# Raw products ahead of the norm, a rotation by copies, and moved modulation tiles in a two-block transformer kernel

### Which function is being tuned?

```python
h = rmsnorm(x, norm1_w) * (1 + sc1) + sh1
u = h @ w_in                      # pool, conv u/b/c, q, k, v, 3 x 1024 gate logits
q = apply_partial_rope(rmsnorm(q, q_norm_w), cos, sin)      # k likewise, 8 heads of 64, 16 rotated
merged = gates[0] * (y_pool @ p_pool) + gates[1] * (y_conv @ p_conv) + gates[2] * (y_attn @ p_attn)
x = x + g1 * (merged @ w_out)
h2 = rmsnorm(x, norm2_w) * (1 + sc2) + sh2
x = x + g2 * ((silu(h2 @ w_gate) * (h2 @ w_up)) @ w_down)   # width 2816
```

### Which lines change?

1. **Raw start.** In block 2 the first RAW = 4 units (q0 to q3) multiply x times the gain, without norm and shift, held in hH and hL, which become PLAIN = 258 columns wide with the shift behind. ACT (`part_raw`) and DVE (`rest_raw`) make these parts during the down products before. ss1 comes behind the first unit. `side_by_side` and the `kept_busy` calls of this place go. ACT takes the raw products to SBUF (`take_raw`), DVE multiplies them by rstd (`scale_raw`), and ACT adds the shift (`raw_squares`). The normed h replaces hH in place, chunk by chunk behind unit 3's reads (`raw_read`). z has a buffer `zs` of eight chunks.
2. **Rotation.** The four rotp products per layer are gone, and their constants. For each of the four pairs POOL issues four copies of 8 rows by 512 from qk2 to `swapped`, ahead of the pooling in its order; the sign moves to the table. SQUARES_AT, REFINE_AT and ROTATE_AT are one step later. On the first entry the norm of x itself is spread over steps 10 to 17.
3. **Gate stage.** AHEAD is 6; ss2 stands behind gt0; `plain_taken` has one operation fewer (a column of half the shift is a product column now); the orders of ACT and DVE are written anew for the six.
4. **Modulation tiles.** Per layer of block 1 there are 18, two more behind down tiles; in layer 0 of block 2 behind gate 4 and 9 and ten gu tiles, none behind down tiles. `modulation` is called when the first down product of a layer is evacuated.
5. **Last down product.** Its chunks are three 256-column matmuls, so its sum lies in one half of the bank; `gather` comes ahead of the evacuations.
6. **Start and end.** The first tile is loaded in two halves and the positions behind it; feed(1) comes within the low parts of h; of the angle steps only step 0 comes before feed(2); 34 instead of 40 `kept_busy` matmuls. out is stored in five parts, the last two of 128 KB.

```diff
-AHEAD = 4
+AHEAD = 6
+RAW = 4
...
+ADA_FIRST = [("up", j) for j in (3, 5, 7, 9, 11, 13, 15)] + [("down", j) for j in (0, 2, 3, 5, 6, 8, 9, 11, 12, 13, 14)]
...
-    (2, 0): [("gate", 4), ("gate", 9)] + [("gu", j) for j in (4, 7, 10, 13, 16, 19, 21)]
-    + [("down", j) for j in (0, 2, 3, 5, 6, 8, 9)],
+    (1, 0): ADA_FIRST,
+    (1, 1): ADA_FIRST,
+    (2, 0): [("gate", 4), ("gate", 9)] + [("gu", j) for j in (4, 6, 8, 10, 12, 14, 16, 18, 20, 21)],
...
-SQUARES_AT = {3: 0, 5: 1, 7: 2, 9: 3}
-REFINE_AT = {4: 0, 6: 1, 8: 2, 10: 3}
-ROTATE_AT = {6: 0, 8: 1, 10: 2, 12: 3}
+SQUARES_AT = {4: 0, 6: 1, 8: 2, 10: 3}
+REFINE_AT = {5: 0, 7: 1, 9: 2, 11: 3}
+ROTATE_AT = {7: 0, 9: 1, 11: 2, 13: 3}
+NORMED_AT = {10 + c: c for c in range(KC)}
...
-    out = ["ss1"]
+    out = []
     for i, u in enumerate(STEPS2):
         out += [f"{u}{t}" for t in range(TT)] if u in ("v0", "v1") else [u]
+        out += ["ss1"] if i == 0 else []
         if i in SQUARES_AT:
             out.append(f"ssp{SQUARES_AT[i]}")
-        if i in ROTATE_AT:
-            out.append(f"rotp{ROTATE_AT[i]}")
     out += ["pw0", "pw1"]
     for i in range(NH2 + 2):
         for k in gates_at(i):
             out += [f"g{HEAD_ORDER[k]}"]
     for kind, n in MIX_STEPS:
         out += [f"g{n}"] if kind == "gate" else [f"{m}{n}" for m in MIXERS]
-    out += [f"wo{n}" for n in range(KC)] + ["ss2"]
+    out += [f"wo{n}" for n in range(KC)]
     for n in range(F2):
-        out += [f"gt{n}", f"up{n}"]
+        out += [f"gt{n}", "ss2", f"up{n}"] if n == 0 else [f"gt{n}", f"up{n}"]
...
+                        if n < KC - 1:
+                            last = wide_product(a, w, both[:, k, :], k == 0, k == kf - 1)
+                        else:
+                            last = split_product(a[:, 0:S], w, (both[:, k, 0:S], both[:, k, S:2 * S]), k == 0, k == kf - 1)
...
+            def project_raw(i, name, L):
+
+                wh, wl = blocks(next_unit())
+                a = open_acc(name)
+                for c in range(KC):
+                    if i == 0:
+                        pe.wait_ge(raw_low, L * (KC + 1) + (c + 2))
+                    last = split_product(a[:, 0:PLAIN], (wh[:, c, :], wl[:, c, :]), (hH[:, c, :], hL[:, c, :]),
+                                         c == 0, c == KC - 1)
+                    if i == RAW - 1 and c < KC - 1:
+                        last.then_inc(raw_read, 1)
+                last.then_inc(acc_full, 1)
...
-                kept_busy(2)
-                sum_squares("ss1", norm2(L, 0))
-                kept_busy(10 if L == 0 else 14)
-                project_side_by_side(STEPS2[:SIDE], normed(H2), hs)
...
+                    elif i < RAW:
+                        project_raw(i, u, L)
+                        if i == 0:
+                            sum_squares("ss1", norm2(L, 0))
+                    else:
+                        project(u, hs, ready=normed(H2) if i == RAW else None)
...
+            def rest_raw(n, L):
+
+                if n == 0:
+                    shift = modall[:, L, 0:KC].unsqueeze(2).to_broadcast([P, KC, PLAIN - S])
+                    dve.wait_ge(raw_high, L * (KC + 1) + 1)
+                    TTN(hL[:, :, S:PLAIN], shift, hH[:, :, S:PLAIN].bitcast(F32), ALU.subtract).then_inc(raw_low, 1)
+                dve.wait_ge(raw_high, L * (KC + 1) + (n + 2))
+                STT(hL[:, n, 0:S], x[:, n, :], raw_gain(L, n), hH[:, n, 0:S].bitcast(F32), ALU.mult, ALU.subtract)\
+                    .then_inc(raw_low, 1)
...
+                take_raw(0)
                 root(A2, "ss1", L)
+                feed(1 + SPLIT)
...
+                round_h(L * (2 * KC) + H2, lambda c: modall[:, L, c:c + 1], lambda c: zs[:, c, :], None, released)
+                feed(3 + SPLIT)
+                take_raw(RAW - 1)
+                feed(4 + SPLIT)
+                raw_squares(0)
...
+                feed(60 + 3 + SPLIT)
+                opened(0)
+                feed(60 + 4 + SPLIT)
+                opened(1)
+                pair_high(0)
+                feed(60 + 5 + SPLIT)
+                opened(2)
+                pair_high(1)
+                feed(60 + 6 + SPLIT)
+                pair_high(2)
...
+                        if c == KC - 3:
+                            feed(1)
+                    dve.wait_ge(pos_in, 16 * 2)
+                    link(nc.vector.tensor_copy(posf, nv[:].bitcast(I32)))
+                    angle(0)
                     feed(2)
-                    for step in range(5, 10):
+                    for step in range(1, 10):
                         angle(step)
...
+                pair = lambda v: v.unsqueeze(1).to_broadcast([P, 2, S])
+
+                def scale_raw(b):
+
+                    for k in (2 * b, 2 * b + 1):
+                        dve.wait_ge(acc_drained[A2.bank(STEPS2[k])], A2.drained(STEPS2[k], L))
+                    both = raw[:, 2 * b:2 * b + 2, :]
+                    TTN(both, both, pair(rstd), ALU.mult).then_inc(raw_scaled, 1)
+
+                feed(SPLIT)
                 root(A2, "ss1", L, L * Y2N + (Y2 + 1))
-                gain = fgains[:, 1, :] if L == 0 else mods[:, 0, :]
-                norm_out(lambda c: gain[:, c:c + 1], lambda c: mod[:, c:c + 1], L * (2 * KC) + H2)
+                for c in range(KC):
+                    STT(zs[:, c, :], x[:, c, :], raw_gain(L, c), rstd, ALU.mult, ALU.mult).then_inc(h_pre, 1)
+                feed(1 + SPLIT)
+                scale_raw(0)
+                feed(2 + SPLIT)
+                for c in range(KC):
+                    dve.wait_ge(hh_ready, L * (2 * KC) + H2 + (c + 1))
+                    STT(hL[:, c, 0:S], zs[:, c, :], mod[:, c:c + 1], hH[:, c, 0:S].bitcast(F32), ALU.add, ALU.subtract)\
+                        .then_inc(h_ready, 1)
+                feed(3 + SPLIT)
+                scale_raw(1)
...
+                        dve.wait_ge(swapped_in[b % 2], 16 * 4 * (L * 2 + b // 2 + 1))
+                        link(TTN(tss[:], swapped[b % 2], pair(trig[:, 1, 3, :]), ALU.mult))
...
+                plain_taken("gt0", 0, L)
+                norm_out(lambda c: mods[:, 1, c:c + 1], lambda c: mod[:, 24 + c:25 + c], L * (2 * KC) + (H2 + KC),
+                         (lambda: feed(60 + 1 + SPLIT), lambda: taken_and_fed("up0", 1)))
+                taken_and_fed("gt1", 2)
+                taken_and_fed("up1", 3)
+                pair_of(0)
+                feed(60 + 5 + SPLIT)
+                pair_low(0)
+                plain_taken("gt2", 4, L)
+                plain_taken("up2", 5, L)
+                pair_of(1)
+                pair_low(1)
+                feed(60 + 6 + SPLIT)
+                pair_of(2)
+                pair_low(2)
...
+                for b in range(4):
+                    pool.wait_ge(qn2_ready, L * 4 + (b + 1))
+                    if b >= 2:
+                        pool.wait_ge(qk2_ready, L * 4 + (b - 1))
+                    for at in (0, 64):
+                        for to, row in ((at, at + 8), (at + 8, at)):
+                            pool.dma_start(swapped[b % 2][to:to + 8], qk2[row:row + 8, 2 * b:2 * b + 2, :]).then_inc(swapped_in[b % 2], 16)
                 pool.wait_ge(pad_ready, L + 1)
```

266 lines of the change are left out of this document (142 added, 124 removed).

### What does the profiler show before the change?

How to read it: one execution, slowest core, us unless ns; L and a number is a source line. 1 busy time by engine, 2 the same in 40 slices (tenths; PEclk the granted TensorE clock), 3 DMA queues, 4 the chain that set the end, 5 groups by cost and what they waited for, 6 DMA issues and landing times.

```text
span 1469.3 us, 27367 instructions
## 1 busy us (share of the span) xinstructions
PE 1450.8 (99%) x11112; PEld 1371.4 (93%) x11112; DVE 1118.5 (76%) x2023; ACT 805.2 (55%) x1428; POOL 70.0 (5%) x76
## 2 busy tenths in 40 slices
PE   9999999999999999999999999999999999999999
PEld 9998999889989999888999998999889999999987
DVE  7888787886888787887886688778878657876654
ACT  6585777444575677434555455444454554654442
POOL 0000000000000000000030220000003003000000
PEclk9999999999999999999999999999999999999999
DMA  9332487884233477883545454767844445455551
GB/s 332 152 138 84 174 296 280 328 309 163 108 140 126 158 285 275 323 306 144 183 162 198 179 188 155 257 251 267 341 173 144 172 144 179 166 174 198 174 198 60
DMA packets 43132, 296.96 MB, mean 202 GB/s; under 512 B 5248, under 2 KB 6016, under 8 KB 7552
## 3 DMA queue, kind: packets, MB, share of 16 engines
q1 hardware_dynamic: 42592, 295.20, 55.4%
q10 hardware_dynamic: 416, 0.02, 0.0%
HBM read 293.62 MB, written 1.05 MB: 201 GB/s over the span
## 4 chain that ended last, share of the span: by engine, by line
PE 86%; DVE 9%; ACT 3%; issue 1%; DMA 1%; SPq 0%; DVEq 0%; ACTq 0%
PE acc L843 19%; PE acc L844 19%; PE acc L845 19%; PE acc L849 13%; PE acc L850 7%; DVE wL L1855 3%; ACT wH L1467 1%; PE ps_t L1011 1%; PE ps_s L998 1%; PE ps_s L996 1%; PE acc L1101 1%; DMA ring<-stream 1%; PE acc L1336 0%; PE acc L1331 0%; DVE x L2557 0%
## 5 line engine op out<-in xcount | busy, mean ns | idle before, releaser
L1855 DVE TENSOR_TENSOR wL<-ring,wH 128x1024 fp32r<-128x1024 f32 x444 | 550.1, 1246 | 215.5 <-ACT wH L1467 207.9
L843 PE MATMUL acc<-hH,wH 128*128 128x256 f32 x2048 | 592.2, 289 | 6.3 <-DVE wL L1855 5.2
L844 PE MATMUL acc<-hL,wH 128*128 128x256 f32 x2048 | 579.3, 283 | 0.0
L845 PE MATMUL acc<-hH,wL 128*128 128x256 f32 x2048 | 579.1, 283 | 0.0
L1467 ACT ACTIVATE wH<-ring 128x1024 fp32r<-128x1024 f32 x444 | 464.1, 1051 | 189.3 <-PE acc L850 117.2
L843 PEld LDWEIGHTS acc<-hH,wH 128*128 128x128 f32 x2048 | 392.4, 192 | 13.5 <-DVE wL L1855 8.0
L844 PEld LDWEIGHTS acc<-hL,wH 128*128 128x128 f32 x2048 | 392.7, 192 | 3.3 <-issue 2.6
L845 PEld LDWEIGHTS acc<-hH,wL 128*128 128x128 f32 x2048 | 392.5, 192 | 0.0
L849 PE MATMUL acc<-aHL,wH 128*128 128x512 f32 x512 | 179.6, 398 | 0.0
L850 PE MATMUL acc<-aHL,wL 128*128 128x256 f32 x512 | 141.1, 281 | 0.0
L849 PE MATMUL acc<-a2HL,wH 128*128 128x512 f32 x352 | 123.1, 397 | 0.0
(11 more groups left out here) (370 smaller groups left out, 2053.8 us busy)
## 6 DMA issues: line engine op xcount, KB each, us to landing
ring<-stream SPq DMA_DIRECT2D x276, 1024.0 KB, 4.8
cst<-consts SPq DMA_DIRECT2D x1, 1363.0 KB, 15.6
x<-xin SPq DMA_DIRECT2D x4, 256.0 KB, 5.0
out<-x SPq DMA_DIRECT2D x4, 256.0 KB, 4.2
onc<-once SPq DMA_DIRECT2D x1, 516.0 KB, 16.0
v1all<-vec SPq DMA_DIRECT2D x1, 355.0 KB, 9.7
v2all<-vec SPq DMA_DIRECT2D x1, 330.0 KB, 18.3
nv<-pos SPq DMA_DIRECT2D x1, 256.0 KB, 5.0
```

The lines of the kernel that those rows point to most:

```text
L843: pe.matmul(out, w[0], y[0], start=first, stop=False)
L844: pe.matmul(out, w[0], y[1], start=False, stop=False)
L845: return pe.matmul(out, w[1], y[0], start=False, stop=last)
L1855: TTN(wL[:, n % SPLIT, :], ring[:, g % RING, half * UNIT:(half + 1) * UNIT], wH[:, n % SPLIT, :].bitcast(F32), ALU.subtract).then_inc(lo_r ...
```

### How fast was the old version?

| | |
|---|---|
| median of 3 runs | 1469.7 us (1469.3 to 1469.87) |
| profiled execution | 1471.11 us, span 1469.3 us |
| granted TensorE clock, mean | 0.999 |
| PE busy | 1450.8 us, 99% |
| DVE busy | 1118.5 us, 76% |
| ACT busy | 805.2 us, 55% |
| POOL busy | 70.0 us, 5% |
| DMA | 297 MB, 202 GB/s |
| TensorE idle, waiting for wL | 5.2 us |

### What did the forecast say?

TensorE was taken as the bound, holding 86% of the chain of waits. Terms 9.7 − 0.9 + 6.8 − 9.3 − 5.6 + 0.5 − 2.3 = −1.1 gave a median of 1470.8 us, "same", range 1456 to 1479.

### Faster or slower?

The edit hardly moved the run time (+0.21%).

The changed kernel takes 1472.87 us (median of 11 runs, 1471.08 to 1476.17); the kernel before, run beside it, 1469.91 us (11 runs, 1469.3 to 1470.98). The ratio is 1.0021, 95% interval 1.0014 to 1.0029: slower by 3 us, just beyond what I had called no change. The forecast was 1470.8 us, "same", range 1456 to 1479. The profiled execution has a span of 1470.9 us where the one before had 1469.3. The new kernel also scatters more, 5.1 us against 1.7 us, and its mean granted clock goes with it: the three runs at 0.994 or 0.995 took 1473.11 to 1476.17 us, the two at 0.998 took 1471.08 and 1472.74.

A forecast was written before the change was run, and what follows sets the result against it.

The forecast's parts named there:

- A: Entries to block 2: raw first four units close TensorE's holes, less a 1.5 us wait at ssp0; +9.7 us gained.
- D: Second FFN's gate stage: six raw units' long row and modulation tiles in nearly every pair lose time; −9.3 us.
- E: Pooling behind POOL's copies: TensorE waits 2.8 us at pw1 in each layer; −5.6 us, bounds 0 to −11.5.
- G: Start: angle steps delay the third unit (−1.4) and shorter filler may lower the clock (0.9); −2.3 us.
- B: Last down product split into 3×256 columns, plus extra columns in matmuls and gate units; −0.9 us.
- C: Rotation leaves TensorE: eight 512-column products of 0.85 us each go; +6.8 us.
- F: End: one DVE update after the last matmul instead of two; +0.5 us.
- The gate cover: Rival: six raw gate units cover the holes, gate-stage term +4.8 instead of −9.3, time 1456.7 us; chance 0.28.
- Start and pooling: Rival: losses at the start and in the pooling are 0, time 1462.9 us; chance 0.12.
- The slow copies: Rival: POOL's copies slow; from 0.96 us each over 0.2% slower, at 1.4 us the time is 1476.7; chance 0.21.
- The raw units: Rival: raw units at block 2's entries don't start early, their gain is 0, time 1480.5 us; chance 0.04.
- slower by over 0.2%: Case: whole kernel slower than before by over 0.2% (2.9 us); chance 0.29, of which 0.21 for slow POOL copies.

The follow-up runs named there:

- run 8: Kernel before with hH and hL rows laid out 258 wide and an unused constant removed, same instructions: 1462.68 us, ratio 0.9947.
- run 9: Kernel before with only the unused 128-column constant removed, so tensors behind the constants lie 512 bytes lower: 1470.08 us, ratio 1.0001.
- run 10: Kernel before without the unused constant and with a 128-byte gap ahead of hH, rows still 256 long: 1464.72 us, ratio 0.9959.
- run 11: Changed kernel with the q and k rotation back on TensorE (eight 512-column products) and no copies on POOL: 1473.89 us, ratio 1.002.
- run 1: Changed kernel with all 24 modulation tiles per layer in block 1 and none in layer 0 of block 2: 1475.76 us, ratio 1.0028.
- run 5: Changed kernel with modulation tiles rearranged, x norm moved into layer 0's attention, third unit's low part ahead of angle steps 3 to 9: 1458.78 us, ratio 0.9921.
- run 6: Changed kernel with the gate stage as before: four raw gate units, ss2 in gt0's seventh chunk, old DVE and ACT order: 1467.38 us, ratio 0.9977.
- run 3: Changed kernel with the eight operations norming x moved from steps 10 to 17 into layer 0's attention, one per head: 1467.81 us, ratio 0.9983.
- run 4: Changed kernel with angle steps 0 to 4 again ahead of the first two units' low parts on DVE: 1471.52 us, ratio 1.001.
- run 7: Changed kernel with pw0 and pw1 and their evacuation moved behind the attention's second step on all engines: 1474.33 us, ratio 1.0028.
- run 2: Changed kernel with the sixteen small copies per layer issued by SP between ring loads instead of by POOL: 1476.59 us, ratio 1.0042.

### Why was the prediction right and wrong?

The number was near by luck. One term that the prediction does not have, worth 8 us or so, covered a gain (A) that was forecast too large and three losses (D, E, G) that were forecast too small. Run 8 has the instructions of before with the tensors where the change puts them, so the terms are best read between it (span 1460.3) and the changed kernel (1470.9), from the starts of the same products in both:

| term | forecast | measured |
|---|---|---|
| A, entries to block 2 | +9.7 (5.2, 4.5) | +8.3 (3.4, 4.9) |
| B, wider and split products | −0.9 | −1.5, small waits with them |
| C, rotation off TensorE | +6.8 | +6.3 |
| D, gate stages (and the down product behind) | −9.3 (7.3, 2.0) | −11.1 (8.0, 2.1, and 1.0 in the down product) |
| E, pooling and first scores | −5.6 | −9.4 (7.4, 1.9) |
| F, end | +0.5 | +0.7 |
| G, start | −2.3 | −3.9 |
| sum | −1.1 | −10.6 |
| where the tensors lie | not in it | +9.0 (run 8 against the profile of before; 7.5 by medians) |

**A** was right in both the gain and the wait that takes part of it: TensorE stands 1.06 us at ssp0, forecast 1.5. It also stands 0.79 us for the last chunk of raw x, which the prediction doesn't have. In layer 0 the base was off: the profile of before has 20.2 us from the last down product to ssp0, runs 8 and 9, with the same order, 19.0 and 19.1 with no stretch at the lower clock; run 10's profiled execution has such a stretch and 20.0. So 1.1 us of "the 8.39 contains it" was a loss of single executions.

**C** is confirmed by run 11 (6.5 us for the eight products). **D** is the step that the prediction had against the meant direction, and it held: the forecast of 2.0 us in layer 1 and 7.3 in layer 0 measured 2.1 and 8.0, the pair period is the 5.94 us that the earlier trace rows gave, and runs 1, 5 and 6 take the loss away by the two causes named, tiles in every pair and the long row of six. What it missed is that DVE enters the down product late (1.05 us).

**E** had the end of the pooling right by compensation: 24.2 us after ssp3 was forecast, 23.2 came (749.26 less 726.11). The copies took 0.52 us each instead of 0.66 and pb 8.3 instead of 9.75, but pa 6.0 instead of 5.1; and the 6.7 us from ssp3 to the normed pair were read to the start of DVE's operation (734.76), which takes another 1.01, an error that DVE made good by writing the pair sooner. The waits at pw1 are 3.4 us in both layers together where 5.6 were forecast. The other 6 us of E stand ahead of the first scores, with the clock behind them, and are not in the prediction. There the failed step is of another kind. "everything after ssp3 is one step later, which E takes up" counted the later rotation for POOL only; for DVE the eight operations on x, in the same steps, came on top, and the prediction never priced them, though the diff has them in NORMED_AT. Run 3 shows 3.3 us of wait for them and the clock's share behind. The x norm stood in the prediction at nothing, and there was no cover for it.

**G** was too small, and its mechanism wrong. "Angle steps 1 to 4 ... now they stand behind the second wL and ahead of the third: −1.4": run 4 puts them back and the third unit does not move. What was lost is DVE's idle time ahead. ACT stood 1.42 us for the third part of x, which is loaded behind half a tile now, where it stood 0.85 and 0.36 for parts of x before; no run puts the loads back, so that cause is argued. The clock's part, taken at 0.9 between 0 and 1.7, was 1.7, but behind the third unit's wait and not behind the filler that the prediction had in mind: by run 4 it goes when that wait is split. Of the 3.9 us, 0.8 come from the base: in run 8's execution the third unit starts at 18.44, in the profile of before at 19.25.

**The rivals.** The gate cover did not work. Start and pooling were not cheap. The slow copies did not come: 0.52 us. The raw units did start early. The range held the time; the case "slower by over 0.2%" came by sizes and not by the mechanism it was given for.

**What stays open.** Why the moving rows' place matters to the matmul, whether the distance from the weights or the address counts, and which is best; only three places were tried (that of before, 128 bytes on by a gap, and that of the wide rows). And the runs of the changed kernel scatter by 5 us: its variants with the same start do too (1467.65 to 1479.53 in run 1), and those with the new start less (run 5: 1457.2 to 1460.5). The start's wait is not the only source: in run 4 no lower clock follows it in the profiled execution, and its runs still go from 1470.32 to 1474.63.

### What carries over to other kernels?

A wait that a bottleneck engine seems to have for another may be the time in which a third catches up: before it is taken away, read who is late next, as run 7 shows, and count the operations that share the moved steps. Cheap work put into "idle" time of a second engine has a price wherever that engine and a third work in turn; spread it by the longest period per pair, not by the mean load. And when only the layout of tensors changes, measure an otherwise unchanged kernel with that layout, or it will pay for, or take the credit of, everything else.

### What was not expected of the hardware?

- The place of the moving operand in SBUF changes TensorE's pace: a chunk of three 256-column matmuls takes 0.360 us or 0.356 us at the same granted clock of 1.00, 7.5 us of 1470 in run 8 and 5.2 in run 10, where a gap of 128 bytes turns the one into the other; moving weights and operand together by 512 bytes changes nothing (run 9).
- A wait can cost up to 1.7 us again by a lower clock behind it: 0.72 over 6 us behind a wait of 2.91 us, 0.58 over 4 us behind one of 4.06, and 0.66 over 4 us behind only 1.90 in run 5. A wait of 1.97 us in run 4 (clock 1.00 from 20 to 26) and one of 2.37 in run 2 (1.00 from 747 to 751) cost nothing more. The stretch of fillers at the entry to block 2 had its clock lowered in the execution of the earlier trace rows and in run 10's, and not in those of runs 8 and 9.
- Thirty-two copies of 16 KB from POOL's queue were issued in 0.52 us each and landed in 1.8 us beside a busy DVE. From SP, whose list carries the weights, four copies were issued 5.2 us after their data stood, behind a wait for a ring slot, and held DVE up for 2.32 us.
